# A gate tile moved to the last third of each pair of heads, and decay scans and a key norm spread over several projection tiles, in a hybrid decoder layer

### What is the reference?

```python
mod = (cond @ ada_w[l] + ada_b[l]).reshape(B, 6, D_MODEL)
sh1, sc1, g1, sh2, sc2, g2 = [mod[:, j] for j in range(6)]
h = _modulate(x, sh1, sc1)
...
u = h @ w_in
u_rw, u_hg, u_mla, u_gate = _split(u, IN_SIZES)
o_a = _rwkv7_branch(u_rw, ...)      # 8 heads x 64, state recursion over 512 tokens
o_b = _hgrn2_branch(u_hg, ...)      # 4 heads x 128: q, f, i, o
o_c = _mla_branch(u_mla, ...)
gates = jax.nn.sigmoid(u_gate).reshape(B, S, N_BRANCHES, D_MODEL)
y = gates[:, :, 0] * (o_a @ proj_a) + gates[:, :, 1] * (o_b @ proj_b) + gates[:, :, 2] * (o_c @ proj_c)
x = x + g1[:, None, :] * (y @ w_out)
...
# in _rwkv7_branch
decay = jnp.exp(-jnp.exp(w.astype(jnp.float32)))
kk = kk / jnp.maximum(jnp.sqrt(jnp.sum(kk * kk, axis=-1, keepdims=True)), 1e-12)
```

### What does the change do?

The gate tile of each pair of heads moves from behind "f" and its conditioning tile to behind "q" and its conditioning tile, in the order of use and in the order of the loads alike. In `POINTS` a step moves from the second product of the inverse to the point behind the transition matrices, where the state chain begins. The four decay scans, made in one row behind the projection tile x = 0, are made one each behind the tiles x = 0 to 3, and the ten steps of the first key norm, made behind x = 2, five each behind x = 8 and x = 9.

```diff
@@ plan
         tiles.append(("f", h, g, (0, P)))
         one_mod()
         one_ada()
-        gate((5, 4, 2, 3)[h])
         tiles.append(("i", h, g, (P, 2 * P)))
         one_mod()
         one_ada()
...
         tiles.append(("q", h, g, (0, P)))
         one_mod()
         one_ada()
+        gate((5, 4, 2, 3)[h])
         tiles.append(("o", h, g, (P, 2 * P)))
         one_mod()
         one_ada()
@@ trunk
-        POINTS = ([3, 2] + [2, 2] * 2 + [2, 1] * 3 + [2, 2, 1] + [1] * 5) * RW_TILES
+        POINTS = ([3, 2] + [2, 2] * 2 + [2, 1] * 3 + [2, 1, 2] + [1] * 5) * RW_TILES
@@ scalar engine, decays(0)
-                    act.wait_ge(sem("log_summed"), RW_TILES)
+                    act.wait_ge(sem("log_summed"), 1)
@@ vector engine, behind projection tile x
                     dve.wait_ge(sem("lora_read"), 8)
-                    for j in range(RW_TILES):
-                        dve.tensor_tensor_scan(DEC[:, j, :], SCR, DEC[:, j, :], 0.0, mul, add).then_inc(sem("log_summed"), 1)
-                    dve.wait_ge(sem("log_summed"), RW_TILES)
-                if x == 2:
-                    for k in range(KEY_STEPS):
+                if x < RW_TILES:
+                    dve.tensor_tensor_scan(DEC[:, x, :], SCR, DEC[:, x, :], 0.0, mul, add).then_inc(sem("log_summed"), 1)
+                if x == 8:
+                    for k in range(5):
+                        key_norm(0, k)
+                if x == 9:
+                    for k in range(5, KEY_STEPS):
                         key_norm(0, k)
```

### What does the profiler show before the change?

How to read it: one execution, slowest core, us unless ns; L and a number is a source line. 1 busy time by engine, 2 the same in 40 slices (tenths; PEclk the granted TensorE clock), 3 DMA queues, 4 the chain that set the end, 5 groups by cost and what they waited for, 6 DMA issues and landing times.

```text
span 595.5 us, 15105 instructions; the slowest of 8 cores (578.0 to 595.5 us)
## 1 busy us (share of the span) xinstructions
PE 517.9 (87%) x6728; PEld 363.5 (61%) x6728; DVE 284.6 (48%) x630; ACT 179.8 (30%) x317; POOL 45.5 (8%) x30
## 2 busy tenths in 40 slices
PE   0755999899989999999799968998977897999995
PEld 0534876676756676766566656776434554676663
DVE  0647377564463364436443832695734322244531
ACT  4345225213431242334123311344622121211110
POOL 0001331140030003000200002000100000000000
PEclk9975999899999999999889976999979997999999
DMA  8999472425426724872366238018589988499930
GB/s 216 288 262 282 118 185 70 142 72 150 137 73 201 222 76 105 254 213 74 98 193 207 92 65 271 1 38 192 205 255 314 349 263 303 152 305 324 366 132 18
DMA packets 91366, 108.44 MB, mean 182 GB/s; under 512 B 11020, under 2 KB 65830, under 8 KB 91303
## 3 DMA queue, kind: packets, MB, share of 16 engines
q1 hardware_dynamic: 90583, 105.26, 57.8%
q10 hardware_dynamic: 720, 2.23, 1.4%
HBM read 107.22 MB, written 0.26 MB: 180 GB/s over the span
## 4 chain that ended last, share of the span: by engine, by line
PE 72%; DVE 12%; SPq 5%; DMA 4%; ACT 4%; issue 3%; DVEq 0%; ACTq 0%
PE bank L664 15%; PE bank L669 8%; PE bank L611 7%; PE bank L612 5%; PE bank L613 5%; PE bank L620 5%; SPq L480 4%; PE bank L587 3%; DMA wring<-in_ada_w 3%; PE bank L816 2%; PE bank L853 2%; PE bank L595 2%; PE bank L832 2%; PE bank L1026 1%; PE bank L905 1%
## 5 line engine op out<-in xcount | busy, mean ns | idle before, releaser
L611 PE MATMUL bank<-hhi,whi 128*128 128x512 f32 (+1 forms) x152 | 66.7, 439 | 8.1 <-DVE wlo L1552 5.2
L561 POOL TENSOR_TENSOR wlo<-wring,whi 128x1024 fp32r<-128x1024 f32 (+1 forms) x18 | 41.5, 2316 | 318.7 <-ACT whi L1154 318.7
L612 PE MATMUL bank<-hlo,whi 128*128 128x512 f32 (+1 forms) x152 | 61.5, 405 | 0.0
L613 PE MATMUL bank<-hhi,wlo 128*128 128x512 f32 (+1 forms) x152 | 61.5, 404 | 0.0
L664 PE MATMUL bank<-arena,late 128*64 128x256 f32 x352 | 43.2, 395 | 1.2 <-issue 1.2
L620 PE MATMUL bank<-hwin,wring 128*128 128x128 f32 (+1 forms) x240 | 38.8, 319 | 3.4 <-ACT arena L1187 2.8
L620 PEld LDWEIGHTS bank<-hwin,wring 128*128 128x128 f32 x240 | 34.4, 224 | 8.3 <-ACT arena L1187 3.0
L611 PEld LDWEIGHTS bank<-hhi,whi 128*128 128x128 f32 (+1 forms) x152 | 29.5, 194 | 14.6 <-DVE wlo L1552 5.3
L1154 ACT ACTIVATE whi<-wring 128x1024 fp32r<-128x1024 f32 (+1 forms) x19 | 19.1, 1031 | 52.1 <-PE bank L613 31.3
L664 PEld LDWEIGHTS bank<-arena,late 128*64 128x64 f32 x352 | 24.9, 141 | 15.1 <-issue 4.9
L613 PEld LDWEIGHTS bank<-hhi,wlo 128*128 128x128 f32 (+1 forms) x152 | 29.4, 193 | 7.4
(11 more groups left out here) (353 smaller groups left out, 918.4 us busy)
## 6 DMA issues: line engine op xcount, KB each, us to landing
wring<-in_w_in SPq DMA_DIRECT2D x20, 1024.0 KB, 10.7
wring<-in_ada_w SPq DMA_DIRECT2D x19, 1024.0 KB, 8.1
arena<-in_ffn_w_up SPq DMA_DIRECT2D x36, 512.0 KB, 11.3
wring<-in_w_in SPq DMA_DIRECT2D x16, 512.0 KB, 5.3
arena<-in_ffn_w_down SPq DMA_DIRECT2D x7, 1024.0 KB, 13.5
arena<-in_ada_w SPq DMA_DIRECT2D x5, 1024.0 KB, 15.6
arena<-in_w_out SPq DMA_DIRECT2D x4, 1024.0 KB, 13.8
wring<-in_ffn_w_up SPq DMA_DIRECT2D x8, 512.0 KB, 7.5
```

The costliest lines, as they stand in the source:

```text
L561: pool.tensor_tensor(split_part(wlo, u, i), by_k(g)[:, :, m0:m1], split_part(whi, u, i).bitcast(F32), ALU.subtract).then_inc(sem("w_lo"), 1)
L611: pe.matmul(o, hi[:, k, :], hhi[:, k, :], start=k == 0, stop=False)
L612: pe.matmul(o, hi[:, k, :], hlo[:, k, :], start=False, stop=False)
L613: q = pe.matmul(o, lo[:, k, :], hhi[:, k, :], start=False, stop=k == depth - 1)
```

### How long did it take before?

| | |
|---|---|
| time, median of 3 runs | 595.18 us (595.12 to 596.69) |
| the profiled execution | 597.57 us; span of the slowest core 595.5 us, of the others 578.0 to 592.4 |
| TensorE matmul busy | 517.9 us, 87% of the span |
| VectorE, ScalarE, GpSimd busy | 48%, 30%, 8% |
| chain that ended last | TensorE 72%, VectorE 12% |
| L1154, ScalarE, high part of a tile's weights | 1031 ns |
| L561, GpSimd, low part of a tile's weights | 2316 ns |
| four decay scans (L1656) | 1.2 us each, from 96.4 us |

### What happened to the run time?

New time over old: 1.0628, so slower.

The changed kernel took 633.4 us (median of 4 runs) against 595.15 us before: 38 us slower, a ratio of 1.0628, 95% interval 1.057 to 1.0686. Spans of the changed kernel's eight cores are 616.4 to 632.1 us.

A forecast was written before the change was run, and what follows sets the result against it. TensorE was taken to bound the four pairs of heads, with weights loaded in order through four slots. A loss of 51 us less a gain of 13 made 38 us slower: 633 us, range 618 to 648.

The forecast's parts named there:

- fills the fronts of the state chain: Front of the state chain: two gate steps fill most of the idle time, 3 to 4 us per pair, about 11 in all.
- a gain of 13 us with the scans: Pairs of heads and projections before them: filled fronts about 11 us, spread scans and key norm 2 us; gain 13.
- a loss of 51 us: Ends of the four pairs: 13 to 14 us for each of three transitions, 41 in all, and about 10 behind the last.
- "f" of the next pair 16 us behind the end of "o": Transition between pairs: "f" starts about 16 us behind "o" instead of 2.6, its weights landing some 13 us after "o".
- 3.3 for splitting them: Transition between pairs: after the next pair's first weights land, their conversion takes 3.3 us before "f" starts.
- The 10.7 us: Load queue: landing time of the next pair's first weights alone; behind the conditioning load, some 13 us after "o".
- 6.7 us at the conditioning tile: Last conditioning tile of a pair: follows 1.4 us behind "o", its load lands after 8.1 us, a stall of about 6.7.
- about 10 behind the last pair: Behind the last of the four pairs: a stall of about 10 us, part of the 51 us loss.
- the spread of scans and key norm: Projections before the pairs: PSUM banks free sooner, where TensorE waited about 2.7 us for VectorE; a gain of 2 us.

### Why was the prediction right?

**What it said.** TensorE bounds the pairs of heads; the moved gate fills the fronts of the state chain (a gain of 13 us with the scans), but pushes the last conditioning group of each pair onto the ring slot of the "q"/"o" weights, so that its load and the next pair's weights behind it start at the end of "o" (a loss of 51 us). Net 633 us, 618 to 648. The kernel took 633.4 us against 595.15 us.

**The main cause is the order of the loads.** Weights come in order through a ring of four 1 MB slots, each load waiting for the group four places before it. With the gate's two groups moved behind "q", the last conditioning group stands four places behind "q"/"o", whose slot is free only when "o" ends. In the changed kernel that load was issued at 176.78 us, at the end of "o", the next pair's weights at 177.19 us, and TensorE stood for 46.3 us in four places in all on the slowest core. The kernel before, with only two loads exchanged so that the same slot is shared and with the gate, the steps and the scans as they were, took 640.2 us, with 46.5 us of such waits. The changed kernel with only its load list reordered, so that the next pair's weights come first and no early load waits for "o", took 590.8 us beside 596.4 us of the kernel before. So the loss comes and goes with the load order.

**How long a stall is: right, with some luck.** The prediction had "f" of the next pair 16 us behind the end of "o": 13 until the weights are there, 3.3 for splitting them. It was 16.5 us (176.7 to 193.2): 12.0 until ScalarE had the weights and 4.5 from there. The 10.7 us at which the prediction put such a load alone is a median over all twenty of them and not the time of one that is issued alone. From the issue of the weights to their first use by ScalarE it was 11.5 us behind a conditioning load (177.19 to 188.74), against 5.8 us in the kernel before, where they were issued alone (166.41 to 172.20). The Trainium skill, "DMA: Bandwidth & Descriptors", section "Queues, rings and completion order", says that on each DMA engine descriptors are consumed in the order of the ring; the traces fit it: 11.5 against 5.8 us here, and with ScalarE's splitting moved back the conditioning load, issued first, was used at 185.7 us and the weights issued behind it at 189.2 us.

**Where TensorE stands: not as described.** The prediction split the stall into 6.7 us at the conditioning tile, for its own load, and the rest at "f". In three of four places all of it lay at the conditioning tile, up to 14.0 us, and not for its load: ScalarE, in program order, waited for the next pair's weights ahead of reading "o", so the PSUM bank of the conditioning tile stayed full. With ScalarE's splitting moved behind that read, the stall divided as foretold (28.5 us at the conditioning tiles, 15.6 us at "f"), and the time stayed at 633.5 us. The wrong picture cost the sum nothing, since the same load ends both.

**Both terms were too large, and the errors cancel.** The sum was a loss of 51 less a gain of 13. The load order cost 43 us (633.4 us against 590.8 us with the loads reordered), and all else in the change gained 6, so that the hit within 1 us is luck; that the loss outweighs the gain several times is not. The four stalls came to 46.3 us of waiting, 7.1 instead of about 10 behind the last pair. Each was followed by work at half clock, which the sum did not have (granted 0.50 for the 8.1 us behind the first one). And the gain was too large. The fronts did fill: their wait fell from 8.4 to 0.4 us, and the two steps behind the first one ran in 1.2 us each instead of 1.9 and 1.8. But the spread of scans and key norm, put at 2 us of gain, gave none: alone it took 596.8 against 594.6 us (ratio 1.0048, 1.0004 to 1.0091). It took away 2.7 us of waiting for PSUM banks and added 4.6 us at the first product of the first pair, which needs operands that VectorE makes behind the same work. TensorE came there sooner and waited for the same engine. The moved gate and the spread together, with a fitting load order, are worth 5.6 us (596.4 to 590.8), not 13; the kernel before was not run with a load list reordered to suit it, so part of the 5.6 us may be the list's.

**What stays open.** The half clock's share of the 38 us was not measured by itself. An estimate from the profiled executions: in the mean of the eight cores the same products kept TensorE busy for 518.2 us in the changed kernel, 511.1 in the kernel before and 511.3 with the loads reordered, so some 7 us are slower work. In the best load order three waits that no semaphore explains (3.3, 2.9 and 2.6 us) remain in the pairs; their cause is open. The kernel before has one like the last, of 2.3 us.

### What carries over to other kernels?

Where weights go in order through a ring of slots, the place of a tile in the list decides two things: when its work runs, and whose release each later load waits for. Before a tile is moved, write down for each load the tile that holds its slot, and how long before its use that tile ends: if the time between is less than a landing (here 1.4 us against 8 or more), reorder the loads apart from the work. And one late load in an in-order queue delays all behind it: with the splitting moved back, 28.5 us of waiting stood at the late load's own tile and another 15.6 us at the next stage's weights.

### What was not expected of the hardware?

Here the wait showed up at the engine that was held, not at the load that held it: the trace put 39.2 us down to a 0.26 us read by ScalarE (L1182), and only the timeline of ScalarE, with 14.1 us of idle time ended by a load, and the chain of waits lead to the load queue. The 1 MB of the next pair's weights was there 5.8 us after its issue when it was issued alone, and about 11 us after it behind another 1 MB, in the changed kernel (11.5) and with two of its loads exchanged (11.1) alike.
